# The RWKV scan's squared factors as block-diagonal 128x128 matrices

**Trace summary.** How to read it: one execution, slowest core, us unless ns; L and a number is a source line. 1 busy time by engine, 2 the same in 40 slices (tenths; PEclk the granted TensorE clock), 3 DMA queues, 4 the chain that set the end, 5 groups by cost and what they waited for, 6 DMA issues and landing times.

```text
span 2938.9 us, 59576 instructions
## 1 busy us (share of the span) xinstructions
PE 2823.7 (96%) x25892; PEld 2614.6 (89%) x25892; DVE 2041.1 (69%) x3553; ACT 582.3 (20%) x1321; POOL 291.6 (10%) x502
## 2 busy tenths in 40 slices
PE   7999998899889999999999999999999999999998
PEld 6888886787887999998899999978889999968998
DVE  6777636545555898986689889726269889853764
ACT  2000003433433102002220020034121031032201
POOL 0001002422520010010001100000000100000000
PEclk8999999999999999999999999999999999999999
DMA  7556413013006786785268868533458857723452
GB/s 286 165 186 237 139 47 111 3 46 101 18 4 203 231 293 219 254 292 187 86 215 273 276 215 278 187 116 115 140 191 264 300 194 258 264 73 101 152 186 94
DMA packets 387491, 514.17 MB, mean 175 GB/s; under 512 B 14032, under 2 KB 344976, under 8 KB 386208
## 3 DMA queue, kind: packets, MB, share of 16 engines
q1 hardware_dynamic: 347632, 366.56, 38.5%
q0 software_dynamic: 39456, 143.67, 14.0%
q10 hardware_dynamic: 144, 0.13, 0.0%
HBM read 509.28 MB, written 1.05 MB: 174 GB/s over the span
## 4 chain that ended last, share of the span: by engine, by line
PE 88%; DVE 6%; DMA 2%; ACT 2%; issue 1%; SPq 0%; DVEq 0%; ACTq 0%
PE PS L2609 39%; PE PS L2669 20%; PE PS L665 6%; PE PS L862 4%; PE PS L696 3%; PE PS L1783 2%; PE PS L1708 2%; PE PS L685 1%; PE PS L2681 1%; PE PS L1559 1%; PE PS L2529 1%; PE PS L1465 1%; PE PS L747 1%; PE PS L2547 1%; DMA W<-in_ffn_in 1%
## 5 line engine op out<-in xcount | busy, mean ns | idle before, releaser
L2609 PE MATMUL PS<-X,W 128*128 128x128 f32 x3360 | 411.9, 276 | 6.7 <-ACT X L2754 3.3
L2609 PEld LDWEIGHTS PS<-X,W 128*128 128x128 f32 x3360 | 393.2, 192 | 8.4 <-ACT JUNK L2792 4.8
L2669 PE MATMUL PS<-ARENA,W 128*128 128x128 f32 (+1 forms) x2816 | 362.2, 288 | 2.1 <-DVE ARENA L2972 1.6
L2669 PEld LDWEIGHTS PS<-ARENA,W 128*128 128x128 f32 x2816 | 346.4, 192 | 12.1 <-DVE ARENA L2972 2.0
L2896 DVE SCALAR_TENSOR_TENSOR ADAW<-ADAW,CB 128x1024 f32<-128x1024 f32 x280 | 332.5, 1220 | 0.6
L2500 POOL DMA_DIRECT2D ADAW<-in_ada_rows x272 | 144.4, 532 | 1821.2 <-DVE ADAW L2896 1476.0
L2609 PE MATMUL PS<-Y,W 128*128 128x128 f32 (+2 forms) x2096 | 312.0, 302 | 2.8 <-DVE Y L3207 1.8
L2609 PEld LDWEIGHTS PS<-Y,W 128*128 128x128 f32 x2096 | 285.2, 192 | 18.7 <-issue 1.8
L2609 PE MATMUL PS<-Y,ARENA 128*128 128x128 f32 (+2 forms) x1632 | 217.1, 286 | 2.2 <-DVE ARENA L2957 2.2
L2609 PEld LDWEIGHTS PS<-Y,ARENA 128*128 128x128 f32 x1632 | 203.1, 191 | 7.5 <-DVE ARENA L2957 3.0
L2943 DVE TENSOR_TENSOR ARENA<-W 128x1024 f32<-128x1024 f32 (+1 forms) x120 | 159.3, 1327 | 15.5 <-DMA W<-in_ffn_in 6.0
(11 more groups left out here) (479 smaller groups left out, 4128.3 us busy)
## 6 DMA issues: line engine op xcount, KB each, us to landing
ADAW<-in_ada_rows POOLq DMA_DIRECT2D x272, 512.0 KB, 4.9
W<-in_ffn_w_gu SPq DMA_DIRECT2D x88, 1024.0 KB, 7.7
W<-in_ffn_in SPq DMA_DIRECT2D x88, 1024.0 KB, 7.5
W<-in_ffn_w_down SPq DMA_DIRECT2D x32, 1408.0 KB, 9.0
W<-in_ffn_out SPq DMA_DIRECT2D x32, 1408.0 KB, 9.1
W<-in_even_w_in SPq DMA_DIRECT2D x40, 512.0 KB, 4.5
W<-in_e_w_in SPq DMA_DIRECT2D x16, 512.0 KB, 4.8
W<-in_e_w_in SPq DMA_DIRECT2D x8, 1024.0 KB, 7.3
```

Of the source, the lines that this page charges most:

```text
L2609: last = mm(block_bank(b, q, half), w[left][:, k, q * P:(q + 1) * P], yb[right][:, k], start=(k == 0 and p not in (2, 5)), stop=(k == 3), ...
L2669: last = mm(block_bank(b, 0, half), w[left][:, k], hb[right][:, k], start=(k == 0 and p not in (2, 5)), stop=(k == PAIRS - 1), skip_group_ ...
```

**Timings so far.**

| | before |
|---|---|
| time, median of 3 runs (lowest to highest) | 2939.76 us (2939.04 to 2943.08) |
| the profiled execution: its own time, its span | 2940.76 us, 2938.9 us |
| TensorE matmul busy | 2823.7 us (96% of the span) |
| TensorE weight load busy | 2614.6 us (89%) |
| VectorE busy | 2041.1 us (69%) |
| ScalarE busy | 582.3 us (20%) |
| GpSimd busy | 291.6 us (10%) |
| mean granted TensorE clock | 0.988 |

**Task.**

```python
def wkv_scan(S0, r, w, k, v, kk, bb, reverse):
    ...
    def step(S, inp):
        rt, wt, kt, vt, kkt, bt = inp
        sk = jnp.einsum('bhij,bhj->bhi', S, kkt)
        S = S * wt[:, :, None, :] - sk[..., None] * bt[:, :, None, :] + vt[..., None] * kt[:, :, None, :]
        return S, jnp.einsum('bhij,bhj->bhi', S, rt)

    S, ys = lax.scan(step, S0, xs, reverse=reverse)
    return S, jnp.moveaxis(ys, 0, 1)
```

**Change tried.**

`M2` and `F2` are kept as 128x128 matrices, one for each pair and direction, with the first head's 64x64 block in the upper left corner, the second head's in the lower right one, and zeros elsewhere. Each of the six products that use them (`R1` to `R3`, `Z1` to `Z3`) is 6 matmuls of all 128 rows for each group, in place of 12 matmuls of 64 rows. ScalarE copies only the first head's blocks out of PSUM, VectorE copies the second head's. The zeros are written once for each buffer. Some buffers move: `P65` into `RS`, `FI` into `DD`'s place.

```diff
-        FI, GS_, AK = M2, FT_, FF_
+        FI, GS_, AK = DD, FT_, FF_
+
+        def blocks(buf):
+            return buf.rearrange("p (m e) -> p m e", m=TQ * 2)
+
+        M2B = [[blocks(unit(16)), blocks(region(15412, [UNIT]))]] * 2
+        F2B = [[blocks(unit(17)), blocks(b)] for b in (SIL[:, :, :].rearrange("p a b -> p (a b)")[:, 0:UNIT], JUNK[:, 0:UNIT])]
...
-        DVE_EV = ["AK", "R1", "R2", "DD", "GG", "Z1", "Z2", "Z3", "STA", "ST"]
+        DVE_EV = ["M2", "AK", "R1", "R2", "DD", "GG", "F2", "Z1", "Z2", "Z3", "STA", "ST"]
...
+            def both_halves(t, g, left, right):
+
+                for q in range(TQ * t, TQ * (t + 1)):
+                    for f in range(2):
+                        c = slice(q * P + f * HD, q * P + (f + 1) * HD)
+                        o = (q % TQ) * P + f * HD
+                        last = mm(bank(t, 0, g)[:, o:o + HD], left[t][:, 2 * (q % TQ) + f], right[:, c], start=True, stop=True)
+                return last
...
                     pe.wait_ge(s_va[t], e_act.after(n, "M2"))
+                    pe.wait_ge(s_vd[t], e_dve.after(n, "M2"))
                     pe.wait_ge(s_po[t], e_pool.after(n, "IND"))
-                    one_bank(t, 0, 1, M2, IND).then_inc(s_pp[t], 1)
+                    both_halves(t, 1, m2, IND).then_inc(s_pp[t], 1)
...
-                    one_bank(t, 0, 0, M2, DD).then_inc(s_pp[t], 1)
+                    both_halves(t, 0, m2, DD).then_inc(s_pp[t], 1)
...
-                    one_bank(t, 0, 1, M2, DD).then_inc(s_pp[t], 1)
+                    both_halves(t, 1, m2, DD).then_inc(s_pp[t], 1)
...
                     pe.wait_ge(s_va[t], e_act.after(n, "F2"))
-                    one_bank(t, 0, 1, F2, DG).then_inc(s_pp[t], 1)
+                    pe.wait_ge(s_vd[t], e_dve.after(n, "F2"))
+                    both_halves(t, 1, f2, DG).then_inc(s_pp[t], 1)
...
-                    one_bank(t, 0, 0, F2, ZZ).then_inc(s_pp[t], 1)
+                    both_halves(t, 0, f2, ZZ).then_inc(s_pp[t], 1)
...
-                    one_bank(t, 0, 1, F2, ZZ).then_inc(s_pp[t], 1)
+                    both_halves(t, 1, f2, ZZ).then_inc(s_pp[t], 1)
...
+            def lower(dst, t):
+                return A(dst[seq][t][half(0), :, 0:HD], blocks(flat(t, 0, 0)[half(0)]), ACT.Copy)
...
-                    flat_out(M2, t, 0, 0).then_inc(s_va[t], 1)
+                    lower(M2B, t).then_inc(s_va[t], 1)
...
-                    flat_out(F2, t, 0, 0).then_inc(s_va[t], 1)
+                    lower(F2B, t).then_inc(s_va[t], 1)
...
+            def upper(dst, t):
+                return V.tensor_copy(dst[seq][t][half(1), :, HD:P], blocks(flat(t, 0, 0)[half(1)]))
...
                 for t in range(NT):
+                    dve.wait_ge(s_pp[t], e_pe.after(n, "M2"))
+                    upper(M2B, t).then_inc(s_vd[t], 1)
+                for t in range(NT):
                     dve.wait_ge(s_pp[t], e_pe.after(n, "AKK"))
...
+                if n == n0:
+                    V.memset(F2B[seq][1], 0.0).then_inc(s_zero, 1)
...
+                for t in range(NT):
+                    dve.wait_ge(s_pp[t], e_pe.after(n, "F2"))
+                    upper(F2B, t).then_inc(s_vd[t], 1)
                 if more:
                     for t in range(NT):
                         first_b(t, n + 1)
...
+            for b in M2B[0] + F2B[0][0:1]:
+                V.memset(b, 0.0)
```

More of the change, by code:

```diff
@@ L445, in build @@
         ZP = region(14896, [2, S + 2])
-        P65 = region(15412, [4, HD + 1])
+        P65 = RS[:, 0:4 * (HD + 1)].rearrange("p (c e) -> p c e", c=4)
         SG = SIL[:, 0, :].rearrange("p (a b) -> p a b", a=2)
@@ L476, in build @@
         KH, BH, VC = unit(4), unit(5), unit(6)
-        MD, ND, IND, M2, DD, FT_, FF_ = [unit(7 + i) for i in range(7)]
+        MD, ND, IND, DG, DD, FT_, FF_ = [unit(7 + i) for i in range(7)]
         MOGG = unit(14, 2).rearrange("p (q f x e) -> p q f x e", q=RT, f=2, x=2)
-        F2, DG, ZZ, ARK, UU1, VT1, KHT, BHT = [unit(16 + i) for i in range(8)]
+        ZZ, ARK, UU1, VT1, KHT, BHT = [unit(18 + i) for i in range(6)]
         MST, ARB_A = unit(24), unit(25)
         ARB = [ARB_A, SIL[:, :, :].rearrange("p a b -> p (a b)")[:, 0:UNIT]]
-        FI, GS_, AK = M2, FT_, FF_
+        FI, GS_, AK = DD, FT_, FF_
[3 more added lines that the diff above has]
+        F2B = [[blocks(unit(17)), blocks(b)] for b in (SIL[:, :, :].rearrange("p a b -> p (a b)")[:, 0:UNIT], JUNK[:, 0:UNIT])]
         def kr4(n):
@@ L520, in build @@
         PE_LAT = PE_EV[:11] + ["YS"] + PE_EV[11:] + ["Y"]
-        DVE_EV = ["AK", "R1", "R2", "DD", "GG", "Z1", "Z2", "Z3", "STA", "ST"]
-        DVE_LAT = DVE_EV[:5] + ["YS"] + DVE_EV[5:] + ["Y"]
+        DVE_EV = ["M2", "AK", "R1", "R2", "DD", "GG", "F2", "Z1", "Z2", "Z3", "STA", "ST"]
+        DVE_LAT = DVE_EV[:6] + ["YS"] + DVE_EV[6:] + ["Y"]
         NCH = 2 * CH
@@ L551, in build @@
         s_po = [sem(f"scan_pool_done{t}") for t in range(NT)]
+        s_zero = sem("second_factor_blocks_cleared")
         s_fi = [sem(f"scan_factor_with_eye{t}") for t in range(NT)]
@@ L751, in rwkv_scan_pe @@
             n0 = CH * seq
+            m2, f2 = M2B[seq], F2B[seq]
             pe.wait_ge(s_init, 1)
@@ L964, in rwkv_scan_act @@
             n0 = CH * seq
+            act.wait_ge(s_init, 1)
             if first:
@@ L999, in rwkv_scan_act @@
                     out(FF_, t, 1).then_inc(s_va[t], 1)
+                act.wait_ge(s_zero, seq + 1)
                 for t in range(NT):
                     act.wait_ge(s_pp[t], e_pe.after(n, "F2"))
-                    flat_out(F2, t, 0, 0).then_inc(s_va[t], 1)
+                    lower(F2B, t).then_inc(s_va[t], 1)
                 for t in range(NT):
@@ L1103, in rwkv_scan_dve @@
             n0 = CH * seq
+            dve.wait_ge(s_init, 1)
             for t in range(NT):
@@ L1143, in rwkv_scan_dve @@
                         ins.then_inc(s_vd[t], 1)
+                if n == n0:
+                    dve.wait_ge(s_zero, seq + 1)
+                for t in range(NT):
+                    dve.wait_ge(s_pp[t], e_pe.after(n, "F2"))
+                    upper(F2B, t).then_inc(s_vd[t], 1)
                 if more:
```

**Predicted.** The prediction took TensorE to set the scan's pace, with almost no slack. It summed 2939.8 us before, plus 57 us for longer products, less 3 us of idle time, to about 2994 us, 8 times in 10 between 2977 and 3007.

**Effect.** Slower: a run takes 2.0% more time than it did.

| | before | after |
|---|---|---|
| time, median (lowest to highest) | 2939.96 us (2939.04 to 2943.08) | 2998.91 us (2994.44 to 3006.78) |
| ratio, 95% interval | | 1.0199 (1.0183 to 1.0216) |
| the profiled execution's span | 2938.9 us | 2992.6 us |
| TensorE matmul busy | 2823.7 us | 2882.2 us |
| weight load busy | 2614.6 us | 2674.8 us |

(The median before is of four runs, three of them those of the table further up.) The kernel became 2.0% slower, between 1.8% and 2.2% by the interval. In the profiled executions TensorE is busy for 58.5 us more, and its idle time falls by 4.8 us, from 115.2 to 110.4 us (span less busy time).

What follows compares the result with a forecast made beforehand.

Steps and rivals of the forecast that it cites:

- The price of the new form: Full 128x128 weights with 64 columns, read elsewhere in the kernel: 0.22 us a matmul, 1.32 us for six.
- The rival: Scan products: full-row matmuls overlap weight loads better, 0.10 us each, product 0.60 us, kernel about 2930 us; chance of faster 0.04.
- 50 to 60 us, nearly all on the path: Scan: 96 products (six steps, two groups, eight chunks) lengthen the path by this, since PE has no slack there.
- 3 us were taken off for idle time given back: Scan: fewer, longer matmuls may return a few us of TensorE's idle time, taken as 3 us.
- 0.52 to 0.62 us more a product: Scan products on TensorE: each gets longer by this although it has half the matmuls.
- VectorE's copies no price: VectorE's copies run beside ScalarE's and find a half idle engine; no time was added for them.
- an overlap of the two quarters of the array: Half products in the scan: about 60 ns a matmul, as the halves lie in different quarters and seem to overlap.

**Why the prediction was right.**

It forecast 2994 us, between 2977 and 3007, for 2998.91 measured.

**The main cause is the time of the products on TensorE.** A product of six matmuls with 128x128 weights takes 1.34 us, the 12 small matmuls of the two halves took 0.70 to 0.80 us, and the scan has 96 of them, nearly all on its path. With the full products alone, and none of the new copies, the kernel took 2993.33 us (1.0170 times before, interval 1.0152 to 1.0188); with everything of the change but the products it took 2950.83 us (1.0027), both beside 2942.40 us of the kernel before.

**The price of the new form was read from the kernel itself.** Another stage already ran 128x128 weights with 64 columns, one matmul after 0.22 us. In the scan it measured 0.223 us, although there each matmul writes an output of its own and none accumulates. The rival, that such matmuls would run at 0.10 us, did not come true.

**The sum came out in part by luck.** The step "50 to 60 us, nearly all on the path" was taken as 57 us, and 3 us were taken off for idle time given back: 54 us. In the scan of the profiled executions TensorE's busy time grew by 63.7 us, more than forecast, and its idle time fell by 8.5 us, also more than forecast; the two misses cancel, and the scan grew by 55.2 us. The forecast's 0.52 to 0.62 us more a product left out what a change between full and small matmuls costs: a full product that takes 1.34 us after another takes 1.48 us after 64x64 matmuls; how much of the 63.7 us that makes is not shown. The measured medians grew by 59 us, and by 55 us when the two kernels were run again.

**The copies.** The prediction gave VectorE's copies no price because they run beside ScalarE's. Beside the longer products that holds: the change took 2997.68 us where the full products without the new copies took 2996.33 us. VectorE's work behind `F2` in the changed kernel, from its timeline, is:

```profile
597.21 0.56 DVE L1116 COPY SIL<-PS 64x384 f32<-64x384 f32 x1 [0.49 <-PE PS L703]
597.80 0.56 DVE L1121 TENSOR_TENSOR ADAW<-PS,CT 128x384 f32<-128x384 f32 x1
598.27 0.55 DVE L1122 TENSOR_TENSOR W<-PS,CT 128x384 f32<-128x384 f32 x1
```

The mask that TensorE needs next is ready at 598.82 us (598.27 + 0.55), and TensorE's full product ends only 0.17 us later (chain of the same kernel):

```profile
597.51 1.48 PE PS L712 x12
598.99 0.51 PE PS L742 x24
```

With half products and the same split copies TensorE waited 0.67 us at this place of one chunk, and the kernel, with the clears and moved buffers of the change, was 8 us slower than before.

**Why the halves are cheap was read rightly too.** The prediction put it down to an overlap of the two quarters of the array. With the same 12 matmuls ordered so that six in a row share a quarter, the kernel took 2970.93 us (1.0097), 28.5 us more than before, where full products alone cost 50.9 us. In that run's trace records that share a quarter start 58 ns apart, and only where one half gives way to the other do neighbours still run in pairs; without any pairs a product would take 24 times 58 ns, 1.40 us (an estimate), no less than the 1.34 us of a full product.

What makes a full product twice as long as the paired halves is the number of columns in its weights. These rows show the records under way at one instant, from the start of the first to the end of the last; the first pair of numbers is the rows and columns of the weights, the second those of the operand that is moved through. Three are from the kernel before: a half product, quarters in turn; another stage with all 128 rows and the two halves of the columns in turn; a third stage with 128 columns and the two halves of the rows in turn.

```profile
604.70 0.40 PE L696 MATMUL PS<-W 64*64 64x64 f32 x8
2017.63 0.40 PE L1718 MATMUL PS<-ADAW 128*64 128x64 f32 x8
1416.60 0.39 PE L1458 MATMUL PS<-ARENA 64*128 64x64 f32 x4
```

The fourth is a full product of the changed kernel:

```profile
602.81 0.39 PE L712 MATMUL PS<-ADAW,SIL 128*128 128x64 f32 x2
```

All four at a granted clock of 1.00, the level of 2.4 GHz. A record is 0.22 us long in the first two rows and 0.27 us in the others. So with 64 weight columns pairs start every 58 ns, with 64 rows or 128; with 128 weight columns the next pair, or the next full record, starts after 112 ns. The columns moved do not set this pace: 128 in place of 64 through full weights moved the kernel only from 2993.33 to 2997.56 us. A half product is 12 pairs of 58 ns, a full one 12 records of 112 ns: the zeros double the columns of the weights and save no step.

The Trainium skill, "TensorE: Matmul & The Clock Gate", section "LDWEIGHTS (loading the stationary operand)", gives a load time that grows with the weights' columns and not with their rows; for 128 columns an estimate by it is 107 ns, for 64 columns 53 ns. The trace agrees, with 112 and 58 ns.

**What to carry to other kernels.**

Fewer matmuls are not less time: before small products are merged into a block-diagonal one, read from the trace what a matmul of the merged form costs, and how far the small ones already overlap. Where few columns are moved through each set of weights (64 and 128 here), padding the weights with zeros costs as much as using them. The order of small products counts as well: with neighbours in different quarters of the array they run in pairs, and the other order cost 28.5 us here. An added operation on a half idle engine is free only as long as nobody waits for what stands behind it in that engine's order.

**What the runs showed of the hardware.**

- A float32 matmul with 128x128 weights takes 0.223 us at 64 columns moved, and 576 of them with 128 columns changed the time of the whole kernel by 4 us.
- The pace of float32 records with 64 columns moved follows the columns of the weights: 58 ns for 64 and 112 ns for 128, each with 64 and with 128 rows. Two records in different halves or quarters of the array share such a step.
- The change of form between neighbours has a price: in the chain a full product takes 1.29 us between transposes, which have full weights too, and 1.48 us after 64x64 matmuls. The transposes lose as well, 0.81 to 0.87 us between half products for 0.66 us between full ones. The Trainium skill, "TensorEngine Tiling (Array Packing)", section "Key Properties", says that a change of the tiling mode drains TensorE. The trace fits, with 0.15 to 0.2 us at such a place; that it is a drain is not shown by a run here.
- 64x64 matmuls follow each other every 29 ns a record on average with neighbours in two quarters in turn (0.70 us for 24), every 58 ns within a run in one quarter, and every 44 ns on average when runs of six matmuls alternate between two quarters.
